# Token-major projections of a three-layer block: weight buffers of 512 rows by 512 columns in place of 1,024 rows by 256 columns

**Trace summary.** One profiled execution on the slowest core, in us unless ns is written; L12 is line 12 of the kernel. 1 busy time (PEld: TensorE's weight loads), 2 busy tenths in 40 slices (PEclk: granted clock), 3 DMA queues, 4 the chain that ended last, 5 costly groups with the idle time before them and its releaser, 6 DMA issues.

```text
span 1262.9 us, 24765 instructions
## 1 busy us (share of the span) xinstructions
PE 1153.4 (91%) x10379; PEld 971.7 (77%) x10379; DVE 629.2 (50%) x1377; ACT 509.6 (40%) x1038; POOL 414.4 (33%) x214
## 2 busy tenths in 40 slices
PE   3999999999897999999998949987999799999996
PEld 3988887899897998565888949865777678678862
DVE  6000004833647169788246483117865766345546
ACT  4222225842324322788432363144863421132321
POOL 4644374873524344101434234122004441000000
PEclk9999999999899999999998979988999898999999
DMA  7433342232122223100321222431003222100001
GB/s 206 139 101 100 100 130 88 68 87 70 65 68 68 79 90 100 34 2 1 101 81 53 68 100 68 124 118 59 2 1 100 67 67 70 55 31 4 3 3 67
DMA packets 73177, 89.59 MB, mean 71 GB/s; under 512 B 1993, under 2 KB 66634, under 8 KB 72938
## 3 DMA queue, kind: packets, MB, share of 16 engines
q1 hardware_dynamic: 70136, 78.65, 19.5%
q0 software_dynamic: 2416, 8.26, 2.6%
q10 hardware_dynamic: 514, 1.11, 0.4%
HBM read 83.75 MB, written 4.26 MB: 70 GB/s over the span
## 4 chain that ended last, share of the span: by engine, by line
PE 72%; DVE 10%; issue 7%; ACT 5%; POOL 3%; DMA 2%; ACTq 0%; DVEq 0%; POOLq 0%
PE bank L468 67%; PE bank L736 2%; ACT arena L1277 1%; POOL ring_parts L2497 1%; PE bank L902 1%; DMA x<-x_kept 1%; PE bank L646 1%; DVE stat L1776 1%; DVE x L1943 1%; POOL arena L2617 1%; ACT ring_parts L1306 1%; DVE stat L1777 1%; DVE arena L1799 1%; DVE arena L1787 1%; DVE x L1796 1%
## 5 line engine op out<-in xcount | busy, mean ns | idle before, releaser
L2497 POOL TENSOR_TENSOR ring_parts<-ring,ring_parts 128x2048 fp32r<-128x2048 f32 (+1 forms) x59 | 268.4, 4550 | 368.0 <-ACT ring_parts L1306 367.8
L468 PE MATMUL bank<-ring_parts,hT_parts 128*128 128x256 f32 x1664 | 331.6, 285 | 18.9 <-DVE arena_parts L1810 10.8
L468 PE MATMUL bank<-hT_parts,ring_parts 128*128 128x512 f32 x896 | 290.2, 402 | 15.9 <-POOL ring_parts L2497 9.8
L468 PEld LDWEIGHTS bank<-ring_parts,hT_parts 128*128 128x128 f32 x1664 | 270.7, 193 | 20.7 <-issue 11.2
L1277 ACT ACTIVATE arena<-bank 128x512 f32<-128x512 f32 (+3 forms) x356 | 166.7, 527 | 270.7 <-PE bank L468 262.3
L468 PE MATMUL bank<-ring_parts,arena_parts 128*128 128x256 f32 x1088 | 257.0, 285 | 3.4 <-POOL hT_parts L2514 3.4
L468 PE MATMUL bank<-arena 64*64 64x64 f32 (+6 forms) x3440 | 217.6, 276 | 6.5 <-DVE x L2323 2.1
L468 PEld LDWEIGHTS bank<-hT_parts,ring_parts 128*128 128x128 f32 x896 | 173.3, 193 | 58.8 <-POOL ring_parts L2497 11.3
L468 PEld LDWEIGHTS bank<-arena 64*64 64x64 f32 (+2 forms) x3440 | 157.8, 142 | 59.4 <-issue 24.1
L468 PEld LDWEIGHTS bank<-ring_parts,arena_parts 128*128 128x128 f32 x1088 | 190.3, 192 | 4.3 <-POOL hT_parts L2514 3.8
L1306 ACT ACTIVATE ring_parts<-ring 128x2048 fp32r<-128x2048 f32 (+1 forms) x59 | 111.0, 1883 | 80.2 <-PE bank L468 80.2
(11 more groups left out here) (241 smaller groups left out, 1460.7 us busy)
## 6 DMA issues: line engine op xcount, KB each, us to landing
ring<-in_a_w_in SPq DMA_DIRECT2D x16, 1024.0 KB, 5.4
ring<-in_w_in SPq DMA_DIRECT2D x15, 1024.0 KB, 5.5
ring<-in_b_w_in SPq DMA_DIRECT2D x10, 1024.0 KB, 5.1
ring<-in_ple_w_gate SPq DMA_DIRECT2D x8, 1024.0 KB, 4.9
arena<-rpb_rows POOLq DMA_DIRECT2D x16, 256.0 KB, 3.4
ring<-in_a_w_out SPq DMA_DIRECT2D x4, 1024.0 KB, 5.0
ring<-in_b_w_out SPq DMA_DIRECT2D x4, 1024.0 KB, 5.0
ring<-in_w_out SPq DMA_DIRECT2D x4, 1024.0 KB, 5.2
```

The source lines that it names most:

```text
L468: return nc.tensor.matmul(o, l, r, start=start, stop=stop)
L2497: nc.gpsimd.tensor_tensor(rounded(r), r, read_back(high_slot(n)[:, 0:m]), ALU.subtract)\
```

**Old kernel.**

| what | value |
|---|---|
| time, median of 3 runs | 1265.69 us (1264.97 to 1266.23) |
| the profiled execution: its own time, its span | 1264.7 us, 1262.9 us |
| TensorE, matmuls busy | 1153.4 us (91%) |
| VectorE, ScalarE, GpSimd busy | 629.2, 509.6, 414.4 us |
| the chain that ended last: TensorE, VectorE | 72%, 10% of the span |
| matmuls of 128x256 on split operands | 3,072, mean 280 to 285 ns of one |
| matmuls of 128x512 on split operands | 1,344, mean 396 to 410 ns of one |
| TensorE idle, released by GpSimd L2514 (first out-projection products) | 3.4 us |

**Task.**

```python
def mixer_a(h, w_in, rpb, w_out):            # w_in 1024 x 4096
    q, k, v, gate = jnp.split(h @ w_in, 4, axis=-1)
    ...                                      # 16 heads of 64, softmax
    return (o * jax.nn.silu(gate)) @ w_out

def mixer_b(h, w_in, q_norm_g, k_norm_g, w_out):   # w_in 1024 x 2560
    q, k, v, gate = jnp.split(h @ w_in, [1024, 1280, 1536], axis=-1)
    q = rms_norm(q by heads, q_norm_g); k = rms_norm(k by heads, k_norm_g)
    q, k = rotary(q), rotary(k)
    ...
    return (o * jax.nn.silu(gate)) @ w_out

for i in range(2):
    x = x + mixer(rms_norm(x, norm_g[i]), ...)
    g = jax.nn.sigmoid(rms_norm(x, ple_norm_g[i]) @ ple_w_gate[i])
    x = x + g * (p[i] @ ple_w_proj[i])       # p: 512 x 256
x = rms_norm(x, final_norm_g)
...                                          # layer C: rms_norm(x) @ w_in_2, mixers, w_out_2
```

**Change tried.** All token-major projections (values of A, both out projections, both embedding gates, queries, keys and values of B, and queries, keys and values of C) now take buffers of 512 rows by 512 columns. A block of 512 columns runs over two buffers: the first half of the contraction for four token tiles into four banks, then the second half into the same banks. The embedding product is made in blocks of 512 columns too, and follows its gate tile by one. What evacuates the banks (ScalarE, VectorE) works on 512 columns. The values of A keep their place ahead of its queries; in C the two pairs of narrow buffers are regrouped as two wide blocks.

```diff
+        def wide_load(name, w, c):
+            for part in range(2):
+                src = w[512 * part:512 * part + 512, c:c + 512].rearrange("(k p) n -> p k n", p=P)
+                load(name + (part,), src, (4, 512))
...
-        for n in range(10):
+        for n in range(3):
+            wide_load(("B", n), A["b_w_in"][0], 512 * n)
+        for n in range(6, 10):
             half(("B", n), A["b_w_in"][0], n)
...
+            def wide(name, consumer, part, i, act, ready=None):
+                key = name + (i,)
+                if part == 0:
+                    wide_banks[key] = begin(key, consumer, apart=True)
+                b = wide_banks[key]
+                w = W3(name + (part,))
+                for k in range(4):
+                    if ready:
+                        ready(4 * part + k)
+                    ins = three(b[:, :], [v[:, 4 * part + k, i * P:(i + 1) * P] for v in act], [v[:, k, :] for v in w],
+                                part == 0 and k == 0, part == 1 and k == 3)
+                if part:
+                    end(ins, key)
+                elif i == NT - 1:
+                    J[name + ("first part",)] = half_last[HI[name + (0,)]] = len(J)
+                    ins.then_inc(filled, 1)
+
+            def wide_all(name, consumer, act):
+                for part in range(2):
+                    need3(name + (part,))
+                    for i in range(NT):
+                        wide(name, consumer, part, i, act)
+                used3(name + (1,))
...
-                for n in range(4):
-                    need3((tag, n))
-                    def jobs(i):
-                        tm3((tag, n, i), "v", W3((tag, n)), i, 0, act, ready=ready if (n, i) == (0, 0) else None)
...
+                for n in range(2):
+                    for part in range(2):
+                        need3((tag, n, part))
                         for i in range(NT):
-                            jobs(i)
-                    else:
-                        tail(jobs, f"ple{l}")
+                            wide((tag, n), "v", part, i, act, ready if (n, i) == (0, 0) else None)
+                            if (n, part) == (1, 1) and i >= 2:
+                                turn(f"ple{l}", i - 2)
...
+                    for i in range(NT + 1):
+                        if i < NT:
+                            wide(("PG", l, n), "a", 1, i, act, lo_ready(tag, i) if n == 0 else None)
+                        if i:
+                            tm3(("PP", l, n, i - 1), "v", pw, i - 1, 512 * n, pT, nk=2, m=512)
+                        if after and n == 1 and i >= 3:
+                            turn(after, i - 3)
...
-            for n in range(5):
+            for n in range(3):
+                m = 8 if n < 2 else 4
                 for i in range(NT):
                     u = 4 * n + i
                     dve.wait_ge(S("B_sq"), u + 1)
...
-            evacuated(dve, ("B", 4, 3))
+            evacuated(dve, ("B", 2, 3))
```

More of the change, by code:

```diff
@@ L198, in half @@
             load(name, cols(w, 256 * n, 256 * n + 256), (KB, 256))
-        AORD = list(range(8, 12)) + list(range(8)) + list(range(12, 16))
+        def wide_load(name, w, c):
[3 more added lines that the diff above has]
+        for n in range(2):
+            wide_load(("Av", n), A["a_w_in"][0], 2048 + 512 * n)
+        AORD = list(range(8)) + list(range(12, 16))
         for n in AORD:
             half(("A", n), A["a_w_in"][0], n)
-        for n in range(4):
-            half(("AO", n), A["a_w_out"][0], n)
-        for n in range(4):
-            half(("PG", 0, n), A["ple_w_gate"][0], n)
-        for n in range(10):
+        for n in range(2):
+            wide_load(("AO", n), A["a_w_out"][0], 512 * n)
+        for n in range(2):
+            wide_load(("PG", 0, n), A["ple_w_gate"][0], 512 * n)
+        for n in range(3):
+            wide_load(("B", n), A["b_w_in"][0], 512 * n)
+        for n in range(6, 10):
             half(("B", n), A["b_w_in"][0], n)
[L209 to L212, removed]
+        for n in range(2):
+            wide_load(("BO", n), A["b_w_out"][0], 512 * n)
+        for n in range(2):
+            wide_load(("PG", 1, n), A["ple_w_gate"][1], 512 * n)
         w_in2 = A["w_in_2"][0]
-        for name, a, b in (("Ckv", 512, 768), ("Csel", 768, 1024), (("Cq", 0), 0, 256), (("Cq", 1), 256, 512),
-                           ("Cwin", 1024, 1280), ("Cbg", 1280, 1408)):
-            load(name, cols(w_in2, a, b), (KB, b - a))
+        load("Ckv", cols(w_in2, 512, 768), (KB, 256))
+        wide_load(("Csw",), w_in2, 768)
+        wide_load(("Cq",), w_in2, 0)
+        load("Cbg", cols(w_in2, 1280, 1408), (KB, P))
         for n in range(2):
@@ L342, in program @@
         p_lo = area(19456, 1024).rearrange("p (k t) -> p k t", k=2)
-        thp = area(22528, 1024).rearrange("p (b d) -> p b d", b=4)
-        tp = area(24576, 512).rearrange("p (b d) -> p b d", b=2)
+        thp = area(22528, 2048).rearrange("p (b d) -> p b d", b=4)
+        tp = area(24576, 1024).rearrange("p (b d) -> p b d", b=2)
         pw_lo, pw_hi = area(8192, 2048), area(10240, 2048)
@@ L355, in program @@
         t2B = area(24576, 1024)
-        sqB = area(25600, 512).rearrange("p (b d) -> p b d", b=2)
+        sqB = area(25600, 1024).rearrange("p (b d) -> p b d", b=2)
         tkB = area(9344, 512)
@@ L519, in tm3, with lo_ready, ready @@
                 end(ins)
-            def tail(jobs, tag):
-                for i in range(3):
-                    jobs(i)
[L525 to L540, removed]
+            wide_banks = {}
+            def wide(name, consumer, part, i, act, ready=None):
[20 more added lines that the diff above has]
+                used3(name + (1,))
+            def lo_ready(tag, i):
+                def ready(k):
+                    if k % 4 == 0 and i < 3:
+                        pe.wait_ge(S("lo_" + tag), 2 * i + k // 4 + 1)
+                    elif k % 4 == 0:
+                        pe.wait_ge(S("lo3_" + tag), k // 4 + 1)
+                return ready
             def act3(tag):
@@ L549, in ready @@
                     pe.wait_ge(S("o_low"), 8 * l + k + 1)
-                for n in range(4):
-                    need3((tag, n))
-                    def jobs(i):
-                        tm3((tag, n, i), "v", W3((tag, n)), i, 0, act, ready=ready if (n, i) == (0, 0) else None)
-                    if n < 3:
+                for n in range(2):
+                    for part in range(2):
+                        need3((tag, n, part))
                         for i in range(NT):
-                            jobs(i)
-                    else:
-                        tail(jobs, f"ple{l}")
-                    used3((tag, n))
+                            wide((tag, n), "v", part, i, act, ready if (n, i) == (0, 0) else None)
+                            if (n, part) == (1, 1) and i >= 2:
+                                turn(f"ple{l}", i - 2)
+                    used3((tag, n, 1))
                     if n == 0:
@@ L574, in ple @@
                 pT = tuple(rounded(v[:, :, :]) for v in (p_T, p_lo))
-                for n in range(4):
-                    need3(("PG", l, n))
+                tag = f"ple{l}"
+                for n in range(2):
+                    need3(("PG", l, n, 0))
+                    for i in range(NT):
+                        wide(("PG", l, n), "a", 0, i, act, lo_ready(tag, i) if n == 0 else None)
+                        if n == 0 and i < 2:
+                            turn(tag, i + 2)
+                    need3(("PG", l, n, 1))
                     if n == 0:
@@ L579, in ple @@
                         pe.wait_ge(S("pw_low"), l + 1)
[L581 to L592, removed]
+                    for i in range(NT + 1):
[5 more added lines that the diff above has]
+                            turn(after, i - 3)
+                    used3(("PG", l, n, 1))
             pe.wait_ge(s_ident, 16)
@@ L604, in _, with ready @@
             act = act3("norm0")
+            for part in range(2):
+                need3(("Av", 0, part))
+                for i in range(NT):
+                    def ready(k):
+                        if k % 4 == 0:
+                            pe.wait_ge(S("lo_norm0"), 2 * i + k // 4 + 1)
+                    wide(("Av", 0), "a", part, i, act, ready)
+                    if (part, i) == (0, 0):
+                        turn("norm0", 3)
+            used3(("Av", 0, 1))
+            wide_all(("Av", 1), "a", act)
             for n in AORD:
                 need3(("A", n))
[L607 to L621, removed]
+                for s in range(2):
+                    fm3(("A", n, s), "a" if n < 8 else "v", ("A", n), s * P, act)
                 used3(("A", n))
@@ L681, in _ @@
             evacuated(pe, ("A", 7, 1))
-            evacuated(pe, ("Av", 11, 3))
+            evacuated(pe, ("Av", 1, 3))
             for j in range(8 + 2):
@@ L695, in _ @@
             act = act3("norm1")
-            for n in range(10):
```

(182 more changed lines are left out.)

**After the run.** The edit cost 1.9% of the run time.

The changed kernel takes 1289.43 us (median; 1289.09 to 1291.52), the kernel before on the same chip 1265.96 us. The ratio is 1.0189 (95% interval 1.0171 to 1.0206): the change makes the kernel 1.9% slower, by 23.5 us. The profiled execution took 1289.77 us, its span is 1288.0 us.

What follows compares the result with a forecast made beforehand. The prediction took TensorE, busy 91% of the span, to bound the projections. It summed -8 (triples) + 1.5 (block B's swallowed saving) - 3.4 (out projections) + 2 (norms) + 5 (block B) to about -3 us: 1262.7 us, range 1255 to 1270.

Steps and rivals of the forecast that it cites:

- Out projections: Both out projections: last four head pairs needed 11 us later, so TensorE's 3.4 us wait there should go.
- Block B: Block B: rotary chain starts about 9.6 us later, ends some 5 us later, swallowing 1.5 us its matmuls save.
- Wide triples: Token-major projections: 1,024 narrow triples become 512 wide ones, 364 us become 356 us, 8 us less on the path.
- Norms: Four norms: additions double in width and embedding products fill gaps differently, 0.5 us each, 2 us slower together.
- The slower case named in the prediction: Whole kernel: rotary chain keeps all stalls, exposed by 9.6 us, and norms cost 2 us more: about 1269 us.

**Why the prediction was wrong.**

The main cause of the 23.5 us by which the kernel became slower is an order of instructions on ScalarE that the prediction did not look at: in each out projection ScalarE copies the transposed embedding before it splits the third weight buffer, and the change moved those transposes from 13.6 to 22.4 us after the start of the projection. With the split put ahead of the copies, and nothing else altered, the changed kernel took 1270.5 us in place of 1289.4, 18.9 us less. The second cause is the later start of block B's rotary chain; with keys and values in narrow buffers alone the changed kernel took 1280.6 us, 8.8 us less. With both edits it took 1258.3 us, 0.5% below the kernel before (interval 0.26% to 0.72%).

- **Out projections, forecast 3.4 us faster: the step that failed.** The prediction said that the second half of the contraction is needed 11 us later, so the 3.4 us of waiting for the last head pairs of the attention output would go. That wait went. But it read only what the first wide block needs, not what stands behind the block in program order and who waits for it. The stages took 7.0 and 7.6 us more (46.53 and 46.24 us became 53.57 and 53.88): each has a new wait of 7.1 us, followed by 5 us of matmuls at a granted clock of 0.53 in the first and 0.50 in the second, where a triple of 512 columns (the three matmuls of one product) started every 1.28 us and not every 0.69. With the order mended the same stages took 44.04 us. The cause does not need wide blocks: the kernel before, with nothing changed but that the transposes stand behind the second narrow weight buffer and not behind the first, and that VectorE takes their banks in that order, had the same two waits and took 14.7 us more than without that move.
- **The clock was not in the sum.** The mean granted clock fell from 0.971 to 0.955. In the first out projection TensorE ran at 2.4 GHz up to the 7.1 us wait, and the clock fell to 1.2 GHz in it (0.87 granted over the 8.15 us with the wait). By the Trainium skill, "TensorE: Matmul & The Clock Gate", section "HAM oscillation — how this bites in real kernels", a wait for the next operand (there one that a DMA brings) can throttle the array, so that the matmuls after it start cold; the trace agrees, with 0.53 granted in the 5 us after the wait and 1.00 from there to the end of the projection. So the cost of the new wait is the wait and the slow stretch behind it: 9.5 us for 7.1 in the first out projection, of which 2.5 us are set off by what the projection saves elsewhere.
- **Block B, forecast about 5 us later: right mechanism, wrong size.** VectorE's rotary chain (norms and rotary parts of keys and queries) starts when the keys are there, and they now come in the last wide block. TensorE's wait for the chain went from 0.92 to 10.3 us, and the stage from 130.8 to 144.1 us, 13.3 us more. The start of the chain was forecast 9.6 us later and came 15 us later. One weight buffer more in front of it is 16 triples, 11.2 us at 0.70 us each; with keys and values in narrow buffers the chain started 9 us earlier than in the changed kernel, and 12 us earlier with the order on ScalarE mended too. The rest of the 15 us goes with the first 33 us of the stage, where TensorE waited 9.2 us and not 6.9, and the granted clock was 0.84 and not 1.00; no run takes these two apart. The length of the chain was forecast 4.6 us shorter and came 2.0 us shorter (57.3 against 59.3 us): a wait of 3.0 us for ScalarE went, but the stalls on GpSimd that were to fall differently were all five still there. In one of them, while GpSimd's split of weights ran from 476.20 us for 4.61 us, an operation of VectorE that takes 0.24 us elsewhere took 4.56. By the Trainium skill, "SBUF — State Buffer", section "SBUF: two separate sides", the two engines share one pair of ports, held for a whole instruction, where VectorE reads two operands from SBUF and GpSimd reads SBUF too; the trace agrees in this row. The five operations took 21.5 us more than their like elsewhere in the changed kernel, 20.5 us before.
- **Wide triples, forecast 8 us faster: sign and size were about right.** Four triples of the wide queries of B took 2.80 us (450.56 to 453.36), 0.70 us each against 0.695 forecast and 2 x 0.3555 for the narrow pair. In C a wide triple took 0.68 us (seven from 807.76 to 812.52) and a narrow pair 2 x 0.36 (seven narrow ones from 779.90 to 782.42 in the kernel before). With 448 wide triples at a gain of 0.011 us and the 64 of C at 0.04, I estimate 7.5 us from these spacings. With both causes mended TensorE was busy 1148.7 us, 4.7 us less than before.
- **Norms, forecast 2 us slower together.** The prediction expected wider additions before four norms to cost time. The stages of the embedding gates, each from one of these norms to the next, came out even (70.32 and 70.62, 83.09 and 82.87 us), although their matmuls got cheaper by 0.011 us for each of 80 wide triples, some 0.9 us a stage. That would fit about 1 us lost at each, but no run isolates the additions.
- **The slower case named in the prediction, 1269 us,** had the rotary chain with all its stalls exposed by 9.6 us and 2 us more at the norms, and not the out projections. With the order on ScalarE mended and the late chain left as it was, the kernel took 1270.5 us. Its mechanism was there, but that the times lie so close is partly luck: block B took 13.2 us more than before the change, the gate stages nothing, and the out projections 4.7 us less.

**What to carry to other kernels.**

When blocks of work get larger, every small job that stands "after block 0" moves with them: list for each engine what comes behind it in program order, and ask which later transfer or split that order holds back. An engine with a low busy share (ScalarE, 39% here) can stop the busiest one by its order alone. When columns are regrouped, put what starts the longest chain on another engine where it ends early, even if that block stays narrow.

**What the runs showed of the hardware.**

A TensorE wait of 7.1 us cost 9.5 and 9.8 us in the two out projections, since the granted clock had fallen to 0.50 when the operands came. The kernel before with only the embedding's transposes moved, whose matmuls were narrow, showed the same: triples of 256 columns started 0.64 us apart behind the wait (298.62 to 299.26 us), and 0.3555 us elsewhere.

Doubling the moving columns from 256 to 512 made a triple in B only 1.5% cheaper per column (0.70 against 0.711 us), and in C 5.6% (0.68 against 0.72 us), although there are half as many weight loads. That fits weight loads that were already mostly hidden at full clock.
